# Two heads' values interleaved, the output projection begun with plain fp32 blocks, and the convolution on 128 columns

### What is the reference?

```python
a_in, q, k, v, logf = ab_project(rms_norm(xp, norm_mix_g[0]), w_in_ab, b_forget, q_norm_g, k_norm_g)
# conformer_conv
val, gate = split(a_in, 2)
glu = val * sigmoid(gate)
full = concatenate([hist, glu])
out = depthwise_conv(full, conv_w, 31 taps) + conv_b
a_out = silu(layer_norm(out, conv_ln_g, conv_ln_b))                 # 512 channels
# fox_attend, 8 heads of 64
s = q k^T * HEAD_DIM**-0.5 + f_q - f_k
p = softmax(where(k_pos <= q_pos, s, -inf))
att = p v                                                          # 512 channels
xp = xp + concatenate([a_out, att]) @ w_out_ab                      # 1024 x 1024
xp = xp + relu(rms_norm(xp) @ w_ff_up)**2 @ w_ff_down               # 4096 hidden
# the same for the new positions of the requests, whose keys and values also come from
# 2 gathered cache pages of 128 rows each; then the second layer: a chunked spatial gate and an MLP
```

### What was edited?

Five things change together.

- The values of a pair of heads are computed in one loop that alternates between the two heads, whose results go to partitions 0 to 63 and 64 to 127; a second buffer `pT_odd` holds the turned probabilities of every other pair. In the requests' scores and values the two requests alternate in the same way.
- The blocks of the output projection are reordered by `FROM_X`: the 4 blocks for the convolution's input come first, for both column halves. They are multiplied in plain fp32 straight from the raw weights, without `w_hi` and `w_lo`, and start when the convolution's output is ready; `turn_own` comes after the second of them. The 4 attention blocks keep the split form.
- The convolution and its layer norm work on 128 columns, two pieces of 64, instead of 158 that include the gap between them.
- `ws`, `sgu_g` and `sgu_b`, parameters of the spatial gate (512 KB each), are placed elsewhere and loaded once the scores are done, instead of after the projection.
- Places of the splits in the queues of ScalarE and VectorE move accordingly; x is turned for its first half after block `FIRST_DONE`.

`FROM_X` is (0,0) (0,1) (1,0) (1,1) (0,2) (0,3) (1,2) (1,3) as (column half, block of two tiles), and `FIRST_DONE` is 6; `use` and `three` are shown above.

```diff
@@ -68,6 +67,7 @@
 
 FROM_X = [(g, half * GB // 2 + n) for half in range(2) for g in range(2) for n in range(GB // 2)]
 FIRST_DONE = FROM_X.index((0, GB - 1)) + 1
+B_NATIVE = B_OUT + GB
 PAIR_SLOTS = 7
 HI_SLOTS = 4
 HI_BLOCKS = 2 * HI_SLOTS
...
@@ -166,6 +166,8 @@
         k_sq = sb("k_sq", [P, 2, H * HD])
         k_tok = sb("k_tok", [P, QT, H * HD])
         kcT = sb("kcT", [P, REQ, PAIRS, NEWC], at=zone_e)
+        pT_odd = sb("pT_odd", [P, 2, S], at=zone_e + 4 * REQ * PAIRS * NEWC)
+        assert zone_e + 4 * REQ * PAIRS * NEWC + 4 * 2 * S <= where[0]
         zone_v, where[0] = where[0], zone_c
         xg = sb("xg", [P, KT, TC])
         sq = sb("sq", [P, 2, S])
...
@@ -213,6 +215,10 @@
         where[0] = zone
         a_hi = sb("a_hi", [P, FT, P], F32R)
         a_lo = sb("a_lo", [P, FT, P], F32R)
+        ws = sb("ws", [P, H, P])
+        sgu_g = sb("sgu_g", [P, D])
+        sgu_b = sb("sgu_b", [P, D])
+        assert zone_c <= where[0] - 3 * 4 * D and where[0] <= zone_e
         x_hi = sb("x_hi", [P, KT, P], F32R)
         x_lo = sb("x_lo", [P, KT, P], F32R)
         relu = sb("relu", [P, 2, G])
...
@@ -287,11 +290,14 @@
 
         def order_of(b):
 
-            return (b - B_SPLIT) // 2 - (GB // 2 if b >= B_V else 0)
+            if B_OUT <= b < B_NATIVE:
+                b = B_OUT - 1
+            return (b - B_SPLIT) // 2 - (GB // 2 if b >= B_V else 0) - (GB // 2 if b >= B_NATIVE else 0)
 
         def block_at(n):
 
-            return B_SPLIT + 2 * n + (GB if 2 * n >= GB else 0)
+            skipped = GB * ((2 * n >= GB) + (2 * n >= 2 * GB))
+            return B_SPLIT + 2 * n + skipped
 
         def split_made(b):
...
@@ -399,13 +405,14 @@
             pool.wait_ge(v_ok, QT)
             store(o["v"], v_nat[:, QT - 1, :])
 
+            pool.wait_ge(s_done, H)
+            pool.dma_start(ws[:, :, :], i["ws"]).then_inc(sgu_in, 16)
+            pool.dma_start(sgu_g[:, :], i["sgu_g"].broadcast_to([P, D])).then_inc(sgu_in, 16)
+            pool.dma_start(sgu_b[:, :], i["sgu_b"].broadcast_to([P, D])).then_inc(sgu_in, 16)
             pool.wait_ge(mix_stored, 16 * MIX_STORES)
             pool.wait_ge(kv_stored, 16 * KEY_STORES)
             pool.wait_ge(w_used, used(B_UP0 - 1))
-            pool.dma_start(ws[:, :, :], i["ws"]).then_inc(sgu_in, 16)
             pool.dma_start(bs[:, :], i["bs"]).then_inc(sgu_in, 16)
-            pool.dma_start(sgu_g[:, :], i["sgu_g"].broadcast_to([P, D])).then_inc(sgu_in, 16)
-            pool.dma_start(sgu_b[:, :], i["sgu_b"].broadcast_to([P, D])).then_inc(sgu_in, 16)
             pool.wait_ge(chunk_stored, 16 * REQ)
 
         @block.tensor
...
@@ -567,17 +574,21 @@
                     mm = pe.transpose(ps[:, 6 + n % 2, P * t:P * t + P], prob[:, n, P * t:P * t + P], ident)
                 mm.then_inc(p_turned, 1)
 
-            def values(n):
-                pe.wait_ge(p_copied, n + 1)
-                if n == 0:
+            def pT(n):
+                return (pT_even, pT_odd)[n // 2 % 2][:, n % 2, :]
+
+            def values(p):
+                pe.wait_ge(p_copied, 2 * p + 2)
+                if p == 0:
                     pe.wait_ge(v_ok, QT)
-                if n >= 4 and n % 2 == 0:
-                    pe.wait_ge(pv_ok, n // 2 - 1)
-                rows = slice(HD * (n % 2), HD * (n % 2) + HD)
+                if p >= 2:
+                    pe.wait_ge(pv_ok, p - 1)
                 for t in range(QT):
-                    mm = pe.matmul(ps[rows, 2 + n // 2 % 2, 0:P], v_nat[:, t, HD * n:HD * n + HD],
-                                   pT[:, n % 2, P * t:P * t + P], start=(t == 0), stop=(t == QT - 1),
-                                   skip_group_check=True)
+                    for n in (2 * p, 2 * p + 1):
+                        rows = slice(HD * (n % 2), HD * (n % 2) + HD)
+                        mm = pe.matmul(ps[rows, 2 + p % 2, 0:P], v_nat[:, t, HD * n:HD * n + HD],
+                                       pT(n)[:, P * t:P * t + P], start=(t == 0), stop=(t == QT - 1),
+                                       skip_group_check=True)
                 mm.then_inc(pv_done, 1)
 
             def turn_page(n):
...
@@ -602,13 +613,15 @@
                 for p in range(PAIRS):
                     pe.matmul(out[0:RQ, NEWC:KS], q_bd[:, p, :], kn_s[:, p, :], start=False, stop=False,
                               skip_group_check=True)
-                for r in range(REQ):
-                    rows = slice(HQ * r, HQ * r + HQ)
-                    for g in range(PAGES):
+                for g in range(PAGES):
+                    for r in range(REQ):
+                        rows = slice(HQ * r, HQ * r + HQ)
                         u = AT["u"].start + NEWC * g
                         pe.matmul(out[rows, 0:NEWC], lf_rep[:, PAGES * r + g, :], cst[:, u:u + NEWC], start=False, stop=False,
                                   skip_group_check=True)
-                    for p in range(PAIRS):
+                for p in range(PAIRS):
+                    for r in range(REQ):
+                        rows = slice(HQ * r, HQ * r + HQ)
                         mm = pe.matmul(out[rows, 0:NEWC], q_bd[:, p, rows], kcT[:, r, p, :], start=False,
                                        stop=(p == PAIRS - 1), skip_group_check=True)
                 mm.then_inc(ss_done, 1)
...
@@ -640,33 +653,32 @@
 
             def channel_sums(src, bank, done):
                 for c in range(CT):
-                    mm = pe.matmul(ps[:, bank, 0:TO], ones[:, :], src[:, c, 0:TO], start=(c == 0), stop=(c == CT - 1))
+                    mm = pe.matmul(ps[:, bank, 0:P], ones[:, :], src[:, c, :], start=(c == 0), stop=(c == CT - 1))
                 mm.then_inc(done, 1)
 
             turn_p(0)
-            for n in range(H):
-                if n + 1 < H:
-                    turn_p(n + 1)
-                values(n)
-                if n == 2:
+            turn_p(1)
+            for p in range(PAIRS):
+                if p < PAIRS - 1:
+                    turn_p(2 * p + 2)
+                    turn_p(2 * p + 3)
+                values(p)
+                if p == 0:
                     for m in range(REQ * PAGES):
                         turn_page(m)
-                if n == 3:
+                if p == 1:
                     sample_scores()
-                if n == 4:
                     pe.wait_ge(conv_done, 2)
                     channel_sums(conv, 5, c_mean)
-                if n == 5:
+                if p == 2:
                     turn_sample()
-                if n == 6:
-                    sample_values()
                     pe.wait_ge(c_sq, CT)
                     pe.wait_ge(sexp_done, 1)
                     channel_sums(conv_sq, 4, c_var)
-            turn_own()
+                    sample_values()
 
             def operand(stage):
-                return lambda k: pe.wait_ge(tl_done, KT * stage + k + 1)
+                return lambda k: pe.wait_ge(tl_done, KT * stage + k + 1 - CT)
 
             def turn_x(stage, j):
...
@@ -690,7 +702,22 @@
 
 
             pe.wait_ge(p_copied, H)
-            to_x(B_OUT, GB, BANK_OUT, t_hi, t_lo, 0, operand(0))
+            for n, (group, block_of_group) in enumerate(FROM_X):
+                b = B_OUT + n
+                if b < B_NATIVE:
+                    pe.wait_ge(*raw_in(b))
+                    for kk in range(KB):
+                        k = KB * block_of_group + kk
+                        pe.wait_ge(c_ok, k + 1)
+                        mm = pe.matmul(ps[:, BANK_OUT[group], :], merged[:, k, :], raw(b)[:, G * kk:G * kk + G],
+                                       start=(k == 0), stop=False)
+                    mm.then_inc(w_used, 1)
+                else:
+                    use(b, BANK_OUT[group], t_hi, t_lo, KB * block_of_group, KT - 1, operand(0))
+                if n == 1:
+                    turn_own()
+                elif n == FIRST_DONE:
+                    turn_x(0, 0)
 
             def mlp(layer, b_up, b_down, stage):
                 def turn_a(g):
...
@@ -872,8 +899,9 @@
 
             def copy_p(n):
                 act.wait_ge(p_turned, n + 1)
-                if n >= 2:
-                    act.wait_ge(pv_done, n - 1)
+                if n >= 4:
+                    act.wait_ge(pv_done, n // 2 - 1)
+                pT = (pT_even, pT_odd)[n // 2 % 2]
                 act.activation(pT[:, n % 2, :], ps[:, 6 + n % 2, :], ACT.Copy).then_inc(p_copied, 1)
 
             def merged_hi(k, ready, n):
...
@@ -882,39 +910,36 @@
 
             for n in range(4):
                 copy_p(n)
-                hi_upto(B_OUT + 4 + 2 * min(n, 2))
             act.wait_ge(kv_stored, 16 * KEY_STORES)
             for n in range(REQ * PAGES):
                 act.wait_ge(kc_turned, n + 1)
                 r, g = n // PAGES, n % PAGES
                 act.activation(kcT[:, r, :, PAGE * g:PAGE * g + PAGE], ps[:, n % 2, :].rearrange("p (a c) -> p a c", a=PAIRS),
                                ACT.Copy).then_inc(kc_ok, 1)
```

(78 more changed lines are left out.)

### What did one profiled run look like?

How to read it: one execution, slowest core, us unless ns; L and a number is a source line. 1 busy time by engine, 2 the same in 40 slices (tenths; PEclk the granted TensorE clock), 3 DMA queues, 4 the chain that set the end, 5 groups by cost and what they waited for, 6 DMA issues and landing times.

```text
span 410.9 us, 4752 instructions; the slowest of 8 cores (407.4 to 410.9 us)
## 1 busy us (share of the span) xinstructions
PE 374.6 (91%) x1754; PEld 294.2 (72%) x1754; DVE 311.1 (76%) x422; ACT 259.5 (63%) x301; POOL 28.9 (7%) x38
## 2 busy tenths in 40 slices
PE   7799999798589969999998999979589999999996
PEld 7598864676476648786776887758467888888885
DVE  2747279989985574875797978779868988869971
ACT  3626243451274366867898677688948989877660
POOL 5002400012810000200000000000000000000000
PEclk9999999989789979999999999999979999999999
DMA  8999988003630016999999999999929999999960
GB/s 189 277 347 326 292 216 274 2 26 108 249 79 2 0 51 187 322 329 328 334 345 349 349 339 341 350 321 337 345 99 328 323 353 336 353 348 343 349 244 26
DMA packets 16278, 103.91 MB, mean 253 GB/s; under 512 B 2240, under 2 KB 2504, under 8 KB 4736
## 3 DMA queue, kind: packets, MB, share of 16 engines
q1 hardware_dynamic: 14544, 98.65, 72.1%
q0 software_dynamic: 1552, 4.41, 4.1%
q10 hardware_dynamic: 160, 0.56, 0.4%
HBM read 102.34 MB, written 1.27 MB: 252 GB/s over the span
## 4 chain that ended last, share of the span: by engine, by line
PE 51%; DMA 21%; DVE 17%; ACT 8%; issue 2%; SPq 0%; ACTq 0%; DVEq 0%
DMA w_raw<-in_w 18%; PE ps L435 14%; PE ps L436 13%; PE ps L437 13%; DVE conv L1084 6%; DVE w_lo L1018 4%; ACT w_hi L767 4%; PE ps L428 3%; DMA xT<-in_x 2%; PE ps L701 1%; PE ps L549 1%; PE ps L578 1%; PE ps L612 1%; ACT h_hi L778 1%; DVE kn_lo L1111 1%
## 5 line engine op out<-in xcount | busy, mean ns | idle before, releaser
L1018 DVE TENSOR_TENSOR w_lo<-w_raw,w_hi 128x2048 fp32r<-128x2048 f32 x82 | 185.7, 2290 | 43.0 <-ACT w_hi L767 42.9
L767 ACT ACTIVATE w_hi<-w_raw 128x2048 fp32r<-128x2048 f32 x82 | 155.3, 1913 | 44.3 <-DMA w_raw<-in_w 35.6
L435 PE MATMUL ps<-w_hi,x_hi 128*128 128x512 f32 x128 | 52.2, 408 | 2.2 <-DVE w_lo L1018 1.8
L435 PE MATMUL ps<-w_hi,a_hi 128*128 128x512 f32 x128 | 51.2, 400 | 0.1
L437 PE MATMUL ps<-w_hi,a_lo 128*128 128x512 f32 x128 | 50.6, 395 | 0.0
L436 PE MATMUL ps<-w_lo,a_hi 128*128 128x512 f32 x128 | 50.6, 395 | 0.0
L437 PE MATMUL ps<-w_hi,x_lo 128*128 128x512 f32 x128 | 50.6, 395 | 0.0
L436 PE MATMUL ps<-w_lo,x_hi 128*128 128x512 f32 x128 | 50.5, 395 | 0.0
L1084 DVE SCALAR_TENSOR_TENSOR conv<-glu,vec,conv 128x158 f32<-128x158 f32 x120 | 36.5, 383 | 0.0
L435 PE MATMUL ps<-w_hi,t_hi 128*128 128x512 f32 x64 | 27.0, 422 | 6.4 <-DVE t_lo L1258 3.2
L435 PEld LDWEIGHTS ps<-w_hi,x_hi 128*128 128x128 f32 x128 | 24.1, 188 | 9.4 <-DVE w_lo L1018 3.7
(11 more groups left out here) (221 smaller groups left out, 497.8 us busy)
## 6 DMA issues: line engine op xcount, KB each, us to landing
w_raw<-in_w SPq DMA_DIRECT2D x89, 1024.0 KB, 11.8
xT<-in_x SPq DMA_DIRECT2D x4, 512.0 KB, 9.9
cst<-in_cst SPq DMA_DIRECT2D x1, 1377.5 KB, 28.7
w_raw<-in_w SPq DMA_DIRECT2D x2, 512.0 KB, 10.9
x<-in_xt ACTq DMA_DIRECT2D x1, 512.0 KB, 3.4
ws<-in_ws POOLq DMA_DIRECT2D x1, 512.0 KB, 9.5
sgu_g<-in_sgu_g POOLq DMA_DIRECT2D x1, 512.0 KB, 15.5
sgu_b<-in_sgu_b POOLq DMA_DIRECT2D x1, 512.0 KB, 20.3
```

Of the source, the lines that this page charges most:

```text
L435: pe.matmul(out, hi, to_hi, start=first, stop=False)
L767: act.activation(w_hi[:, m % HI_SLOTS], w_raw[:, n // 2 % PAIR_SLOTS], ACT.Copy).then_inc(hi_done, 2)
L1018: dve.tensor_tensor(w_lo[:, n // 2 % PAIR_SLOTS], w_raw[:, n // 2 % PAIR_SLOTS], w_hi[:, m % HI_SLOTS].bitcast(F32), ALU.subtract).then_in ...
```

### What were the times without the change?

| | before |
|---|---|
| median of 3 runs | 413.78 us (412.08 to 413.99) |
| the profiled execution | 412.73 us |
| its span, slowest core (all cores 407.4 to 410.9) | 410.9 us |
| PE busy | 374.6 us (91%) |
| VectorE (DVE) busy | 311.1 us (76%) |
| ScalarE (ACT) busy | 259.5 us (63%) |
| bytes moved by DMA | 103.91 MB, mean 253 GB/s |
| chain that ended last | PE 51%, DMA 21%, DVE 17%, ACT 8% |

### What did the forecast say?

Bound by VectorE until the softmax, TensorE through the attention, then the weight stream after the output projection. Terms 4.7 + 1.5 + 6 + 4 + 2 = 18 us took 413.8 to about 396 us, range 390.5 to 402.5.

### Faster or slower?

Run time went down by 3.8%.

The changed kernel takes 397.8 us (median of 4 runs, 397.0 to 398.6) beside 413.9 us before: a ratio of 0.962, 95% interval 0.958 to 0.965. That is 16.1 us less, near the 396 us forecast. The profiled span fell from 410.9 to 395.8 us on the slowest core.

A forecast was written before the change was run, and what follows sets the result against it.

The forecast's parts named there:

- the output projection's term: Output projection: following the values directly ends a 3.2 us wait and about 2 us at slow clock; net 4 us saved.
- the weight stream's: Weight stream: the gate's 1.5 MB of parameters move into the idle stretch, 4.5 us of stream, of which 2 counted.
- VectorE before the softmax: VectorE ahead of the softmax: one 2.2 us split leaves, some 82 narrower taps save 2.5 us; 4.7 us in all.
- The wait and the clock ahead of the later scores: TensorE ahead of the later scores: its wait mostly goes, and some of its slow clock; 1.5 us saved.
- The attention, 6 us: Attention: interleaving products whose results go to different partitions saves 6 us in all, after ScalarE's copies eat some.
- The values of seven heads: Attention, heads' values at about 1.02 us a head: interleaving pairs saves up to 4 us of 8.
- The requests' scores: Attention, scores of the two requests: interleaving them saves up to 2 us.
- the requests' values: Attention, values of the two requests: interleaving them saves up to 1 us.
- ScalarE's copies: Attention: copies on ScalarE eat some of the interleaving's saving, 1 us taken off, leaving 6 us.
- The way in which the time might have ended on the other side: First fp32 blocks reached late by the norm, exponentials and copies chain, stream restarting no earlier: 416 us; slower by over 0.5%, chance 0.02.

### Why was the prediction right in its sum, and where its steps missed?

The sum, 18 us forecast and 16.1 measured, was right, and partly by luck: the output projection's term was 3.7 us too large and the weight stream's 3.4 us too small, and the two nearly cancel.

**The main cause.** The largest part comes from the plain fp32 blocks at the head of the output projection (with the block order and the places of the splits that go with them) together with the early load of the gate's parameters. With both undone, and all the rest of the change kept, the kernel took 404.9 us where the changed one took 393.9 and the one before 411.4 (median span of cores 0 to 3): 11.0 of 17.5 us (over all cores whose granted clock was 0.95 or more, 405.1, 395.0 and 411.1: 10.1 of 16.1). By stages: 2.2 us of split ahead of the softmax, 2.5 us in the attention (24.4 against 21.9), 1.3 us in the projection's stage, and 4.7 us behind it (247.7 against 243.0). The narrow convolution gives 2.5 us more: with the split put back, the stage up to the softmax took 45.3 us, against 47.8 before. With the two heads of a pair and the two requests computed one after the other, but still side by side in the queue, the attention took 1.9 us and the stage behind it 0.5 us longer; the whole kernel took 398.0 us, 4.1 more, of which 1.7 us are not placed. The parts are not additive.

**VectorE before the softmax, 4.7 us forecast: right.** One split of 2.2 us left it and each tap fell from 0.298 to 0.266 us; the stage, from VectorE's last split before 60 us to the softmax's first maximum, fell from 47.82 to 43.09 us.

**The wait and the clock ahead of the later scores, 1.5 us: too much.** The stage from the first maximum to the first turned probabilities gained 0.6 us, 9.63 to 9.01.

**The attention, 6 us: near, 5.6, and by the overlap that was forecast, but for one term that gave nothing.** The stage runs from the first turned probabilities to the start of the last values, 27.9 us before and 22.3 after, as medians of the cores. On core 0 before it took 27.9 us and on core 1 after 21.5, and TensorE's waits in it were the same (1.8 and 1.9 us), so what fell is its own work, by 6.4 us. The values of seven heads, 1.02 us each, became those of three pairs, 1.02 us each: 4.1 us, 4 forecast. The requests' scores took 4.5 us before and 2.7 after: 1.8 us, 2 forecast. The rest is 0.4 us for heads turned in twos and 0.4 us for narrower channel sums. The term that failed is the requests' values, 1 us forecast: 1.84 us before and 1.84 after. The kernel before shows why (core 0):

```profile
130.82 1.05 PE L609 MATMUL ps<-cst,lf_rep 128*32 128x256 f32 x4
...
135.29 0.66 PE L567 MATMUL ps<-cst,prob 128*128 128x128 f32 x4
...
141.69 1.02 PE L627 MATMUL ps<-v_nat,pT_s 128*64 128x512 f32 x2
142.64 1.92 PE L631 MATMUL ps<-vc,pT_s 128*32 128x512 f32 x8
144.48 1.34 PE L643 MATMUL ps<-conv_sq,ones 128*128 128x158 f32 x8
```

The scores run from 130.82 to 135.29 us. The two records of L627 take 0.95 us, so by my estimate from them eight of the same 512 columns one after the other would take 3.8 us; the requests' values (L631) took 1.84. The two requests, one after the other in the queue as they stood, already overlapped in full there, and interleaving had nothing to add.

The Trainium skill, "TensorEngine Tiling (Array Packing)", section Key Properties, says that tiles of the array work independently of each other. By that rule the heads, and the requests, whose results lie in different partitions, should overlap, and here they do; how much also went by the order in the queue. The values of a pair of heads took 2.04 us before (two of 1.02, with other work between them), 1.51 with the heads one directly after the other, and 1.02 interleaved.

The forecast took off 1 us for ScalarE's copies. With the projection in the split form again, and with it two weight splits of 1.93 us between these copies, TensorE waited 2.3 us for one of them instead of 0.3, and the stage took 23.9 us instead of 21.9. So the overlap is worth its full length because the same change took the splits out of ScalarE's queue.

**The projection, 4 us: missed; its stage, from the start of the last values to the first product of the MLP, gained 0.3 us.** The products did end earlier: on core 0 the last one begins 15.4 us after the last values begin, before it was 18.8. The step that failed is that the MLP would follow as before. In the new block order the first column half is complete only after 6 of 8 blocks, so only 2 blocks, 2.8 us, remain to cover the chain over the new x, its turning, one weight split on each engine and `x_lo`. Before, 4 blocks covered it. VectorE's lines of this chain, core 0, before:

```profile
159.14 0.69 DVE L1268 TENSOR_TENSOR x<-ps,x 128x512 f32<-128x512 f32 x1 [6.96 <-issue]
...
164.71 1.12 DVE L1282 SCALAR_TENSOR_TENSOR x_lo<-ps,vec,x_hi 128x128 fp32r<-128x128 f32 x4
```

and after:

```profile
142.83 2.29 DVE L1043 TENSOR_TENSOR w_lo<-w_raw,w_hi 128x2048 fp32r<-128x2048 f32 x1 [3.03 <-ACT w_hi L794]
145.04 0.68 DVE L1295 TENSOR_TENSOR x<-ps,x 128x512 f32<-128x512 f32 x1
148.38 2.29 DVE L1043 TENSOR_TENSOR w_lo<-w_raw,w_hi 128x2048 fp32r<-128x2048 f32 x1 [2.67 <-ACT w_hi L794]
150.59 1.12 DVE L1309 SCALAR_TENSOR_TENSOR x_lo<-ps,vec,x_hi 128x128 fp32r<-128x128 f32 x4
```

The chain takes 5.6 us in both. After the change it also begins 1.4 us late, since another split stands ahead of the new x: the half's last product begins at 143.16 us, and x could have followed 0.5 us later, as it did before (158.66 and 159.14). TensorE waits 0.9 us for x and 3.3 us for `x_lo`. With the split between x and `x_lo` moved behind `x_lo` the stage took 16.1 us instead of 19.0 and the whole 2.3 us less than the changed kernel beside it: most of the expected gain was there (19.4 to 16.1 us), and this wait had eaten it.

**The stream, 2 us: too small; 5.4 measured.** The forecast saw that it restarts with the first freed slots, but counted only the bytes moved. The restart now comes 14.4 us ahead of the MLP's first product instead of 8.9 (core 0: 136.7 to 151.1, before 156.3 to 165.2), and 1.5 MB, 4.5 us of stream, is out of its way. Before, TensorE waited for weights in layer 0's MLP (core 2, from the MLP's start through its down projection):

```profile
PE ps L435 <- DVE w_lo L1018: 2.4, 3, 1.1
```

The down projection took 48.5 us before and 45.8 after, with no such wait. The up projection ahead of it fell from 51.0 to 49.8 us and the spatial gate behind it from 51.1 to 49.1, while the second layer's MLP kept its times. Either of the two parts alone is enough for the down projection: it stayed at 45.8 us with only the split form back, and with only the parameters late, and rose to 49 with both. The gate's 2.0 us are not shown to come from the stream: in the later runs, on another chip, it took 50.5 us in the changed kernel and 50.9 with both parts undone.

The way in which the time might have ended on the other side did not come: the convolution's output was ready in time, and the plain blocks begin at once behind the last values, at 133.08 us on core 0.

### What carries over to other kernels?

Where a stream stands with full slots through a stage that uses none of them, freeing the first slot earlier and moving other transfers into the standstill both give it a lead for later. Such parts are not additive: here either one was enough to end the waits for weights in the down projection, and one undone alone can look free. When the order of blocks changes, count what work is left behind the first finished half: it must cover the whole chain to the next stage's operand, weight splits in the same queues included. Splits that leave an engine's queue can be worth more in an unrelated chain behind them than in the product they served: here 2.2 us on VectorE ahead of the softmax and 2.0 us on ScalarE in the attention, beside 1.2 us in the projection's stage.

### What did the runs show of the hardware beyond what was expected?

- The two-piece access of a tap (2 x 64 columns instead of 158 in one) costs nothing that shows: 0.298 to 0.266 us, 1.06 ns for each of the 30 columns that went. Four operations that read the same tile in one piece in both kernels, those that centre the convolution, fell by as much, from 1.01 to 0.88 us together.
- Two heads' products next to each other in the queue, not interleaved, take 1.51 us a pair; interleaved 1.02. The two requests' values, with 4 records of 512 columns each, take 1.84 us either way.
- The granted clock of 150 to 160 us is 0.83 in the changed kernel, behind its wait of 3.3 us: seven products are 0.43 us apart, where those before and behind them are 0.23 apart. With the wait at 0.33 us it is 1.00.
